# First weight block of each dense stage and the router in unsplit float32, and the norms at the stage edges divided between ScalarE and VectorE

### Which function is being tuned?

```python
def first_block(...):
    x = layer_norm(x, ln0_g, ln0_b)
    for layer in range(2):
        shift, scale, gate = modulation(c, ada_w[layer, 0], ada_b[layer, 0])
        h = x * (1.0 + scale) + shift
        y = hybrid_mixer(h, ...)                      # begins with h @ w_in[layer]
        x = layer_norm(DN_ALPHA * x + (1.0 + gate) * y, post_ln_g[layer, 0], post_ln_b[layer, 0])
        shift, scale, gate = modulation(c, ada_w[layer, 1], ada_b[layer, 1])
        h = x * (1.0 + scale) + shift
        y = swiglu(h, ...) if layer % 2 == 0 else moe_swiglu(h, w_router, ...)   # router: h @ w_router, top 2 of 8
        x = layer_norm(DN_ALPHA * x + (1.0 + gate) * y, post_ln_g[layer, 1], post_ln_b[layer, 1])
    return x

def second_block(x, ...):
    for l in range(2):
        h = rms_norm_2(x, norm_mix[l]) * (1 + sc_a) + sh_a
        proj = h @ w_in[l]                            # then two attentions
        x = x + g_a * (jnp.concatenate([o_m, o_d], axis=-1) @ w_out[l])
        h = rms_norm_2(x, norm_ffn[l]) * (1 + sc_f) + sh_f
        x = x + g_f * ((jax.nn.silu(h @ w_gate[l]) * (h @ w_up[l])) @ w_down[l])
    return x
```

### What does the change do?

The first weight block of seven dense stages (all but the one of the experts) isn't split: TensorE multiplies it in float32 with the unsplit features, from the ring as it landed, and the same holds for the router. To keep the unsplit features, `hT` moves to a place of its own, so that `hl` no longer overwrites it. Nothing of the next stage is split ahead of an edge; the second and third blocks are split after it. The filler falls from 6 to 2 matmuls at seven edges and from 18 to 3 at the first. The norm's scaling of the first 128 tokens goes from VectorE to ScalarE, that of the other 128 stays on VectorE in two halves, each with a signal of its own; the mean squares and the epsilon go into ScalarE's activations (`eps`). In the stages 1, 5 and 7 the features are split in the order 2, 3, 0, 1, since the second block there needs the upper chunks first. A layer norm's rows and some loads of biases move to later places.

```diff
--- before.py
+++ after.py
-        hT, hl = sb_over("hT", [128, 8, 256], "hl")
+        hA, hl = sb_over("hA", [128, 8, 256], "hl")
...
-        hTf, hlf = (v[:, :, :].rearrange("p k c -> p (k c)") for v in (hT, hl))
-        hg = [QKf[:, 1024 * j:1024 * j + 1024].rearrange("p (k s) -> p k s", k=8) for j in range(2)] + [hTf[:, 1024:2048].rearrange("p (k s) -> p k s", k=8)]
+        hAf, hlf = (v[:, :, :].rearrange("p k c -> p (k c)") for v in (hA, hl))
+        hT = QKf[:, 2048:4096].rearrange("p (k c) -> p k c", k=8)
...
 
-        WHOLE = [("wout", l, i) for l in range(2) for i in (2, 3)]
+        FIRST = {("win", 0, 1280): ("win", 0, 1536), ("ffn", 0, "w1", 0, 0): ("ffn", 0, "w1", 0, 1), ("win", 1, 1280): ("win", 1, 1536),
+                 ("win2", 0, 6): ("win2", 0, 7), ("ffn2", 0, "w1", 0, 0): ("ffn2", 0, "w1", 0, 1),
+                 ("win2", 1, 6): ("win2", 1, 7), ("ffn2", 1, "w1", 0, 0): ("ffn2", 1, "w1", 0, 1)}
+        WHOLE = [("wout", l, i) for l in range(2) for i in (2, 3)] + list(FIRST)
...
 
-        STAGE = [("win", 0, 1280), ("ffn", 0, "w1", 0, 0), ("win", 1, 1280), ("moe", 0, "w1", 0, 0),
-                 ("win2", 0, 6), ("ffn2", 0, "w1", 0, 0), ("win2", 1, 6), ("ffn2", 1, "w1", 0, 0)]
+        STAGE = [("win", 0, 1536), ("ffn", 0, "w1", 0, 1), ("win", 1, 1536), ("moe", 0, "w1", 0, 0),
+                 ("win2", 0, 7), ("ffn2", 0, "w1", 0, 1), ("win2", 1, 7), ("ffn2", 1, "w1", 0, 1)]
...
+            if key in FIRST:
+                return turn_of[FIRST[key]] + 1
...
-            for k in range(i + 2, i + look + 1):
-                if k >= len(split) or (split[k][0:2] != split[i][0:2] and split[k][0] in ("win", "ffn", "win2", "ffn2", "moe")):
+            for k in range(i + 1, i + look + 1):
+                if k >= len(split) or k != moe0 and (split[k][0:2] != split[i][0:2] and split[k][0] in ("win", "ffn", "win2", "ffn2", "moe")):
...
+        def order_of(m):
+
+            return (2, 3, 0, 1) if m in (1, 5, 7) else (0, 1, 2, 3)
 
...
-            def to_features(key, src, ready, steps=range(4)):
+            def to_features(key, src, ready, steps=range(4), second_half=None):
                 ban = {}
                 for t in range(2):
                     for name in ready[t]:
                         pe.wait_ge(*at(*name))
                     for kk in steps:
+                        if t and kk == 2 and second_half:
+                            pe.wait_ge(*at(*second_half))
                         if t == 0:
...
                 last_down(s, key)
 
-            def up(s, key, g, n, m, fresh):
-                if n == "w1" and key[0] != "moe":
+            def up(s, key, g, n, m, unready):
+                if n == "w1" and key[0] != "moe" and (*key, n, g, 0) not in FIRST:
                     summed(turn_of[(*key, n, g, 0)])
                 ban = [psum(s.part, *key, "up", g, n, h) for h in range(len(results_of(g)))]
                 steps = 8 // len(halves_of(g))
                 for k in halves_of(g):
+                    if (*key, n, g, k) in FIRST:
+                        first_up((*key, n, g, k), m, ban)
+                        continue
                     wh, wl = weights(s, *key, n, g, k)
                     wh, wl = (w[:, :].rearrange("p (k c) -> p k c", k=steps) for w in (wh, wl))
                     for c in range(2 * len(ban)):
                         ps, z = ban[c // 2][:, 256 * (c % 2):256 * (c % 2) + 256], slice(128 * c, 128 * c + 128)
                         for q in range(steps):
                             kc = steps * k + q
-                            if fresh and c == 0 and kc % 2 == 0:
+                            if kc // 2 in unready:
                                 pe.wait_ge(*at("h", m, kc // 2))
+                                unready.remove(kc // 2)
                             x = product(ps, wh[:, q, z], wl[:, q, z], hh[:, kc, :], hl[:, kc, :], kc == 0 and c % 2 == 0, kc == 7 and c % 2 == 1)
                     x.then_inc(*s.prod(("use", s.part, (*key, n, g, k)), (s.part, *key, "up", g, n)))
+
+            def first_up(key, m, ban):
+
+                w = ring[where[key] % NS][:, :].rearrange("p (k c) -> p k c", k=4)
+                pe.wait_ge(*at("arrived", where[key]))
+                for c in range(4):
+                    for kc in range(4):
+                        if c == 0:
+                            pe.wait_ge(*at("hT", m, kc))
+                        x = pe.matmul(ban[c // 2][:, 256 * (c % 2):256 * (c % 2) + 256], w[:, kc, 128 * c:128 * c + 128], hT[:, kc, :],
+                                      start=kc == 0 and c % 2 == 0, stop=False)
+                x.then_inc(*main.prod(("use", "main", key)))
 
             def down(s, key, i, tiles, y_free):
...
-                token_block(1280, 256)
+                first_block()
...
+                first_project()
+                for i in (7, 8, 9):
                     project(i)
...
                 ps = psum("router")
-                pe.wait_ge(*at("router weights"))
+                pe.wait_ge(*at("router rows"))
                 for kc in range(8):
-                    if kc % 2 == 0:
-                        pe.wait_ge(*at("h", 3, kc // 2))
-                    x = product(ps[0:8, 0:256], rth[:, kc, :], rtl[:, kc, :], hh[:, kc, :], hl[:, kc, :], kc == 0, kc == 7)
+                    pe.wait_ge(*at("hT", 3, kc))
+                    x = pe.matmul(ps[0:8, 0:256], rtr[:, kc, :], hT[:, kc, :], start=kc == 0, stop=kc == 7)
...
-            busy(18, ps=Y[1][1])
+            busy(3, ps=Y[1][1])
...
-            to_features(("h", 1), XN, [[("xn", 1, 0)], [("xn", 1, 1)]])
-            busy(6, ("r", 0, 0, 0))
+            to_features(("h", 1), XN, [[("xn", 1, 0)], [("xn", 1, 1, 0)]], second_half=("xn", 1, 1, 1))
+            busy(2, ("r", 0, 0, 0))
...
             def layer_norm(i):
+
                 roots_next()
                 for t in range(2):
-                    sd(("ln", i, t), stat(4, "ln", i)[:, 2 * t + 1:2 * t + 2])
+                    mv = stat(4, "ln", i)[:, 2 * t:2 * t + 2]
+                    act.wait_ge(*at("ln", i, t, "var"))
+                    act.activation(mv[:, 1:2], mv[:, 1:2], ACT.Sqrt, bias=eps[:, 0:1]).then_inc(*main.act(("ln", i, t, "sd")))
+                    if i and t == 0:
+                        act.wait_ge(*at("ln", i, 0, "offset"))
+                        act.activation(XN[:, 0, :], XN[:, 0, :], ACT.Identity, bias=stat(1, "ln offset", i), scale=mv[:, 1:2]).then_inc(*main.act(("xn", i, 0)))
                 together(i)
 
             def rms_rows(m, ready):
+
                 roots_next()
                 ss = stat(4, "rms", m)
                 for t in range(2):
                     for h in range(2):
-                        c = slice(512 * h, 512 * h + 512)
+                        c, v = slice(512 * h, 512 * h + 512), ss[:, 2 * t + h:2 * t + h + 1]
                         act.wait_ge(*at(*ready(t, h)))
-                        act.activation(XN[:, t, c], X[:, t, c], ACT.Square, accum_out=ss[:, 2 * t + h:2 * t + h + 1]).then_inc(*main.act(("rms", m, t)))
-                    sd(("rms", m, t), ss[:, 2 * t:2 * t + 1])
+                        act.activation(XN[:, t, c], X[:, t, c], ACT.Square, accum_out=v).then_inc(*main.act())
+                        act.wait_ge(*main.act.last())
+                        if h == 0:
+                            act.activation(v, v, ACT.Identity, bias=eps[:, 1:2], scale=1.0 / 1024).then_inc(*main.act())
+                        else:
+                            act.wait_ge(*main.act.last())
+                            act.activation(v, v, ACT.Sqrt, bias=ss[:, 2 * t:2 * t + 1], scale=1.0 / 1024).then_inc(*main.act(("rms", m, t, "sd")))
+                    if t == 0:
+                        act.wait_ge(*at("rms", m, 0, "root"))
+                        act.activation(XN[:, 0, :], X[:, 0, :], ACT.Copy, scale=ss[:, 1:2]).then_inc(*main.act(("n", m, 0)))
                 together(m)
 
             def modulated(m):
...
-                    for kk in (odd - 1, odd):
-                        act.wait_ge(*at("hT", m, 2 * kk + 1))
-                        act.activation(hh[:, 2 * kk:2 * kk + 2, :], hT[:, 2 * kk:2 * kk + 2, :], ACT.Copy).then_inc(*main.act(("hh", m, kk)))
+                for kk in order_of(m):
+                    act.wait_ge(*at("hT", m, 2 * kk + 1))
+                    act.activation(hh[:, 2 * kk:2 * kk + 2, :], hT[:, 2 * kk:2 * kk + 2, :], ACT.Copy).then_inc(*main.act(("hh", m, kk)))
...
-                block(1280)
+                high_halves(main, turn_of["win", l, 1536] + 1)
...
-                dve.bn_aggr(mv[:, t, :], stat(12, "ln bs", i, t)).then_inc(*vec())
-                settled()
-                dve.tensor_scalar(mv[:, t, 1:2], mv[:, t, 1:2], 1e-5, None, ALU.add).then_inc(*vec(("ln", i, t, "var")))
-
-            def normalized(i, t, src):
+                dve.bn_aggr(mv[:, t, :], stat(12, "ln bs", i, t)).then_inc(*vec(("ln", i, t, "var")))
+
+            def root_of(i, t):
 
```

(146 more changed lines are left out.)

5 lines of the change are left out of this document (3 added, 2 removed).

### Where does the old version spend its time?

One profiled execution on the slowest core, in us unless ns is written; L12 is line 12 of the kernel. 1 busy time (PEld: TensorE's weight loads), 2 busy tenths in 40 slices (PEclk: granted clock), 3 DMA queues, 4 the chain that ended last, 5 costly groups with the idle time before them and its releaser, 6 DMA issues.

```text
span 2091.9 us, 29071 instructions
## 1 busy us (share of the span) xinstructions
PE 1984.9 (95%) x11900; PEld 1719.1 (82%) x11900; DVE 1673.0 (80%) x1753; ACT 1170.5 (56%) x1316; POOL 72.3 (3%) x121
## 2 busy tenths in 40 slices
PE   8989999999799999999999999998899999889999
PEld 8778898886678887888888888788689988869998
DVE  6778888887788998989898888878878887866444
ACT  3644433464667677777676767546444435654432
POOL 6001000000000000000000000000010000000000
PEclk9989999999999999999999999999899999989999
DMA  9845999644499999999999999924359995324552
GB/s 354 281 173 189 357 348 352 213 145 166 178 341 337 351 373 341 342 356 372 322 357 362 365 335 351 336 84 155 128 197 355 350 356 172 122 69 153 182 185 97
DMA packets 251213, 554.42 MB, mean 265 GB/s; under 512 B 10077, under 2 KB 75857, under 8 KB 251073
## 3 DMA queue, kind: packets, MB, share of 16 engines
q1 hardware_dynamic: 247252, 544.13, 73.4%
q0 software_dynamic: 3552, 8.29, 1.2%
q10 hardware_dynamic: 268, 0.07, 0.0%
HBM read 551.40 MB, written 1.05 MB: 264 GB/s over the span
## 4 chain that ended last, share of the span: by engine, by line
PE 69%; DVE 15%; ACT 7%; DMA 4%; issue 4%; SPq 0%; ACTq 0%; DVEq 0%
PE bank L499 21%; PE bank L500 20%; PE bank L501 20%; DVE ring_lo L1985 4%; ACT ring_hi L1288 3%; DMA ring<-in_ffn_w_dram 2%; DVE acc L1925 2%; PE bank L901 1%; PE bank L1101 1%; DMA ring<-in_w_in_dram 1%; DVE work L2170 1%; DMA ring<-in_ada_w_dram 1%; DVE XN L2069 1%; PE bank L535 1%; DMA ring<-in_w_gate_dram 1%
## 5 line engine op out<-in xcount | busy, mean ns | idle before, releaser
L1985 DVE TENSOR_TENSOR ring_lo<-ring,ring_hi 128x2048 fp32r<-128x2048 f32 x417 | 949.4, 2286 | 252.0 <-ACT ring_hi L1288 249.3
L1288 ACT ACTIVATE ring_hi<-ring 128x2048 fp32r<-128x2048 f32 x417 | 795.0, 1913 | 473.9 <-PE bank L501 225.5
L499 PE MATMUL bank<-hh,ring_hi 128*128 128x256 f32 x1152 | 328.1, 285 | 10.6 <-DVE ring_lo L1985 7.8
L500 PE MATMUL bank<-hl,ring_hi 128*128 128x256 f32 x1152 | 325.9, 283 | 0.0
L501 PE MATMUL bank<-hh,ring_lo 128*128 128x256 f32 x1152 | 325.8, 283 | 0.0
L501 PE MATMUL bank<-ring_hi,hl 128*128 128x256 f32 (+2 forms) x768 | 235.6, 307 | 0.0
L499 PEld LDWEIGHTS bank<-hh,ring_hi 128*128 128x128 f32 x1152 | 220.9, 192 | 14.1 <-issue 7.6
L499 PE MATMUL bank<-ring_hi,hgh 128*128 128x512 f32 (+1 forms) x576 | 221.0, 384 | 8.0 <-DVE ring_lo L1985 3.1
L500 PEld LDWEIGHTS bank<-hl,ring_hi 128*128 128x128 f32 x1152 | 221.0, 192 | 0.9 <-issue 0.5
L499 PE MATMUL bank<-ring_hi,hh 128*128 128x256 f32 (+2 forms) x672 | 211.5, 315 | 10.5 <-DVE ring_lo L1985 5.5
L501 PEld LDWEIGHTS bank<-hh,ring_lo 128*128 128x128 f32 x1152 | 221.0, 192 | 0.0
(11 more groups left out here) (427 smaller groups left out, 2822.6 us busy)
## 6 DMA issues: line engine op xcount, KB each, us to landing
ring<-in_moe_w_dram SPq DMA_DIRECT2D x264, 1024.0 KB, 5.3
ring<-in_ada_w_dram SPq DMA_DIRECT2D x48, 1024.0 KB, 8.1
ring<-in_w_mod_dram SPq DMA_DIRECT2D x48, 1024.0 KB, 7.5
ring<-in_w_in_dram SPq DMA_DIRECT2D x40, 1024.0 KB, 6.0
ring<-in_ffn_w_dram SPq DMA_DIRECT2D x33, 1024.0 KB, 6.8
ring<-in_w_gate_dram SPq DMA_DIRECT2D x22, 1024.0 KB, 5.2
ring<-in_w_up_dram SPq DMA_DIRECT2D x22, 1024.0 KB, 5.2
ring<-in_w_down_dram SPq DMA_DIRECT2D x22, 1024.0 KB, 5.1
```

The costliest lines, as they stand in the source:

```text
L499: pe.matmul(ps, xh, wh, start=first, stop=False)
L500: pe.matmul(ps, xh, wl, start=False, stop=False)
L1288: act.activation(ring_hi[i % NH][:, 0:z], ring[n % NS][:, 0:z], ACT.Copy).then_inc(*s.hi(("hi", home(s, i), i)))
L1985: dve.tensor_tensor(ring_lo[n % NS][:, 0:z], ring[n % NS][:, 0:z], hi, ALU.subtract).then_inc(*s.lo(("lo", home(s, i), i)))
```

### What were the times without the change?

| | |
|---|---|
| median of three runs | 2095.27 us (2092.72 to 2098.48) |
| the profiled execution | 2093.67 us, span 2091.9 us |
| PE busy | 1984.9 us (95%) |
| PEld busy | 1719.1 us (82%) |
| DVE busy | 1673.0 us (80%) |
| ACT busy | 1170.5 us (56%) |
| granted TensorE clock, mean | 0.981 |
| HBM | 264 GB/s over the span |
| PE waits for XN of the layer norms (L2012) | 2.6 us in 4 waits |

### What did the forecast say?

It took the kernel as bound by TensorE, 95% busy, with the change acting at eight stage edges. Terms summed to 8.3 - 15.6 = -7.3 us, two corrections were let cancel, giving 2088 us, between 2079 and 2097.

### What happened to the run time?

New time over old: 0.9958, so close to no change.

The changed kernel takes 2086.21 us (median of 8 runs, 2081.21 to 2088.14), the kernel before 2095.44 us (8 runs, 2090.65 to 2098.48). The ratio is 0.9958, with a 95% interval of 0.9946 to 0.9969: 0.42% or about 9 us faster.

A forecast was written before the change was run, and what follows sets the result against it.

The forecast's parts named there:

- The cost of longer products: At seven stage edges, an unsplit first block grows from 5.76 to 6.87 us, 1.1 us each: +7.8 us.
- The removed filler: At seven edges, the filler falls from twelve passes, 1.5 us, to four, 0.5 us: -7 us.
- the feature waits: At the stage edges, TensorE's waits for the low half of the features, 5.6 us, go.
- The norms: Waits for normalized rows (3.5 us) and layer norms (2.6 us): halves and fewer small VectorE steps take half, -3 us.
- The low half of the second block: After the first block, TensorE still waits for it, 0.5 us at the last edge; much of the earlier start may go.
- The way to 2103 us: Second block's low half comes later at most edges, removed time reappears as waits, 8.3 us stay; slower had chance 0.12.
- the part of them that was expected to go: TensorE's 27.1 us of waits for low halves: some comes back, as seven weight blocks no longer pass VectorE; no size given.

### Why was the prediction right, and which of its terms were wrong?

The prediction was 2088 us, in a range of 2079 to 2097, with "faster" the likeliest; measured were 2086.21 us, a ratio of 0.9958 to the kernel before. The direction and the mechanism held. Several terms of its sum were off and others were missing, so that the sum came out 2 us from the measurement is in part luck.

**The main cause.** The gain comes from the first product of each dense stage no longer waiting for split features: it reads the modulated columns as they are made. With this one wait put back at the seven dense edges (and with it the order in which the features are split, all else as changed), the kernel took 2103.63 us, a ratio of 1.0044 to the kernel before, 18 us slower than the changed kernel, with 17.9 us of waits for the low half of the features, and first blocks that took 8.6 to 9.8 us instead of 7.1 at five edges, since the granted clock fell behind the wait (0.59 at the first attention). That is what the early start is worth in a kernel with the short filler. Against the kernel before, the stretch from the filler's start to the second block is 6.7 us shorter over the seven dense edges, longer products included: 2.7 us of it with the long filler left in place, and 4.0 us by its cut. Beside it stand rows that come earlier because VectorE's queue is emptier, 4.8 us at the second mixer, and a loss of 7.4 us at the second feed-forward; both are told below. With the norms of before and all else as changed it took 2085.29 us (0.9959), the full gain; with the new norms alone 2093.69 us (0.9991, interval 0.9977 to 1.0005).

**The cost of longer products (predicted +7.8 us): right.** An unsplit product of 256 columns was priced at 0.43 us from blocks of 512 columns; it measured 0.43 us (two passes, 0.216 us apart), against three passes of 0.12 us. A block lasts 1.1 us longer, as predicted. It is why the early start is needed for any gain: with it taken away the kernel was slower than the kernel before (ratio 1.0044). The Trainium skill, page "FP8 and Floating Point Precision", section "TensorE Precision Notes", says that true float32 takes four passes through the array. The trace agrees roughly: 0.43 us are 3.6 times the 0.12 us of one float32r pass of the same width.

**The removed filler and the feature waits (predicted -7 and -5.6 us): mechanism right, the filler's size too large.** Both lie in the same gap and were added up, though a new wait, that for the modulated columns, takes their place. At the last edge the gap from the filler's start to the first product fell from 2.19 to 0.88 us, by 1.3 us, where the two terms together claim 1.8. With the filler put back the kernel took 2088.95 us (0.9972 against 0.9958, the intervals overlap), 2.9 us and not 7. In that trace the four matmuls were worth 0.9 us at the first attention, 0.5 at the router and at most 0.2 at the other five edges, while 2.3 us came from the first mixer, whose filler (18 to 3) the sum had left out. At the last edge the earlier start went into the longer block and a short wait for the second block's low half, and the change is worth nothing there. From the filler on, the profit lies at edges where the old gap was longer: the first mixer (2.6 us), the first attention (2.6) and the first feed-forward (1.2).

**The norms (predicted -3 us): not confirmed.** Alone they gave 1.9 us with an interval that holds zero, and taken out of the changed kernel they left its time as it was. One edge is hidden from both measurements. At the second feed-forward the new norms alone let the filler begin 3.0 us earlier behind the sums (7.66 us, not 10.70), but half of that went into a longer wait for split features; in the changed kernel, with the new norms or the old, the 4.5 us wait for a modulation's sum ended last there. What the norms are worth without that wait wasn't tried.

**The low half of the second block (predicted to give back some 0.5 us an edge): right in kind, and at the last edge too large.** At the last edge the low half was ready 7.9 us after the filler began, as before, and the second block started 0.06 us behind it, some 0.2 us later than the first block would have let it. The prediction had 0.5 us there, since it let the first product start at once behind the filler; it started 0.88 us after the filler began and not 0.5, as the modulated columns came only then. At the second attention the wait was 0.43 us. At six of the seven edges this low half set the start of the second block, so a still earlier first product would gain nothing there. The way to 2103 us, low halves that come later than before and give all of it back, didn't occur: TensorE's waits for low halves were 27.5 us against 27.1, and the part of them that was expected to go didn't go either.

**Two things that the prediction left out.** Its sum held neither of them. First, it saw that nothing is split ahead of an edge any more, but not that the split had pulled other work with it. VectorE adds modulation blocks just before the low half that follows them in the plan. Without a block to split, the last modulation block of the second feed-forward stage was added only behind the norm, though its data were there. TensorE waited 4.5 us, and its granted clock was 0.64 in the window in which the wait ended and 0.50 in the next 3 us, half of 2.4 GHz, which cost another 2.9 us. With this one sum moved ahead of the residual the edge was 7.4 us shorter and the kernel took 2075.89 us (0.9914). From the stage's last sums to the second block it then took 13.3 us, against 20.7 in the changed kernel and 18.3 in the kernel before. The Trainium skill, page "TensorE: Matmul & The Clock Gate", part 1, says that the array's clock is gated by how busy it has been and stands at 1.2 or 2.4 GHz; the trace agrees: the granted clock was 0.50 from 1533 us on, and 1.00 at this edge once the sum was moved.

Second, the same emptying of VectorE's queue helped at the second mixer. There the split ahead (2.3 us) and a layer norm's rows (2.4 us) together kept the residual some 2.8 us behind the sum. With both gone it began as soon as the sum was there; with the rows put back alone it was 0.4 us later. Counted from TensorE's sums, the filler began 4.8 us earlier than before (5.82 us, not 10.63), which is most of the 5.3 us gained up to the second block; 1.0 us of those went again in a wait for the next low half. With the norms of before it was 3.6 us of the 4.8. In the kernel before, TensorE also ran at half clock behind its waits at this edge (the third figure from the right is the granted clock):

```profile
397.00:400.00 3.00, 1.55 (x6) 1.15 (x7) 2.24 (x10) 0.28 (x2) 0.00 (x0) 0.56 0.88 280
400.00:403.00 3.00, 3.00 (x16) 3.00 (x15) 2.90 (x6) 2.71 (x6) 0.00 (x0) 0.50 0.01 5
```

and in the changed kernel it did not:

```profile
395.00:398.00 3.00, 2.31 (x19) 1.82 (x17) 2.79 (x10) 1.32 (x4) 0.00 (x0) 1.00 1.10 362
398.00:403.00 5.00, 5.00 (x24) 4.41 (x24) 3.57 (x7) 5.00 (x8) 0.00 (x0) 1.00 0.45 142
```

So the sum counted the filler at seven edges some 5 us too high and missed a loss of 7.4 us, and it missed gains of 4.8 us at the second mixer and 2.3 us at the first, beside longer gaps closed at the first feed-forward and the first attention. That these nearly cancelled is luck.

**What stays open.** How the 4.8 us at the second mixer divide between the earlier residual and the clock wasn't separated, nor was the cut of the filler run without the early start. The stages between the edges moved by a net +3.7 us in the two profiles, with +4.7 us in the first 40 us, where the clock differed; why the second feed-forward stage gave 3.3 us back, and the last attention took 1.9, wasn't tried.

### What carries over to other kernels?

Where an operand has to be split for faster passes, let the first block behind a serial stretch use the unsplit operand: here it cost 0.07 us for each product, 1.1 us for a block, and was worth it where the gap it closed was longer than that; price each edge by itself. Count a gap once: what is removed from it ends at the next thing that becomes ready, here the modulated columns and then the second block's low half. And when work ahead of a boundary is dropped, look at what its place in the program order had carried along, since a sum of 2.6 us that slid behind the norm cost 7.4 us.

### What did the hardware show beyond what was expected?

Short waits of TensorE cost more than their length. Behind the 4.5 us wait the granted clock fell to 0.50, and the same sums and transpositions took 2.9 us more. Behind waits of 2.5 to 2.8 us for the features, at five of seven edges, the first block took 8.6 to 9.8 us instead of 7.1; at the other two, the last among them, it took 7.14 us behind 2.48 us of waiting, and the granted clock stayed at 1.00. Why these two differ wasn't found.
